# Third stage's norm three slots later, masks last on VectorE, seven pairs' rows loaded ahead

## The chip, the cores and the metric

One Trainium2 chip, eight NeuronCores. Each core takes one of the eight batch rows, so all cores run the same program on their own data and exchange nothing. The metric is the device time of the slowest core in microseconds: 1844.83 as the median of three runs (1843.41 to 1849.17). The engines of a core are TensorE (PE; its weight loads are listed as PEld), VectorE (DVE), ScalarE (ACT), GpSimd (POOL) and SyncE (SP), which here only issues DMAs.

## The reference

One decoder layer on x of 4096 positions by 1024 channels per core, in five steps:

```
proj = x @ w_in                      # queries, keys, values of two mixers
oa = rms_norm(mixer_a(qa, ka, va))   # window of 128 keys, 8 heads, sinks
ob = rms_norm(mixer_b(qb, kb, vb))   # 8 heads, distances 0, r, .., w for (128,1), (512,4), (2048,16)
h = layer_norm(ALPHA * x + concat(oa, ob) @ w_o)
u = causal_dwconv(h @ w_up)          # three taps over positions
y = layer_norm(ALPHA * h + (gelu(u_gate) * u_val) @ w_down)
```

The three patterns of mixer B are merged by their softmax denominators. D_FF is 2816, that is 22 blocks of 128 channels for the gate and 22 for the value.

## The kernel before

**Stages.** Heads are worked in pairs of two: pairs 0 to 3 are mixer A, 4 to 7 mixer B. Stage one projects x tile by tile (eight tiles of 512 positions, entries "P" of the list SEQ) and works mixer A in between. Stage two works pairs 4 to 7 one after the other; a pair has 43 units (NUB): twelve of pattern 16, then for each of eight tiles the units of patterns 1 and 4. Stage three is the norm after the mixers, the output projection and the gated MLP, tile by tile; it has its own list, ORDER.

**A unit of attention** is written out as entries of SEQ, and each engine walks the whole list in order and does its share: "S" is the score matmuls (TensorE, L579) and the exponential (ScalarE, L712) of a unit, "M" the mask, a product with a table (VectorE, L865), "V" the matmuls with values and with ones (TensorE, L610), two steps behind S. When the last V of a group of units is done, "E" evicts its sums (VectorE L875 or L886, for pattern 16 also ScalarE L727), "L" takes the reciprocal of the denominators (ScalarE), "U" multiplies (VectorE, L898) and SP stores the pair's rows of that tile to DRAM (accT_d). A V that opens a group waits for the eviction of the group two before it. "Q" is a block of the query or key projection of a later pair (TensorE L559, evicted by VectorE L854); there are 48.

**The norm of tile 0** lies inside the last pair of stage two, at the steps in FIRST_ROWS counted from LAST_PAIR: "sq" are four squares on ScalarE of the tile's mixer rows `at` (128 partitions, eight pairs, 512 positions; L676), "rms" sums them with thin matmuls (L503), "wo" are eight blocks of the output projection (L512), each added to x by VectorE (L797, L800), "ln1a" and "ln1b" the layer norm of 128 positions (statistics and scaling on VectorE, L806 to L812, then the gain and the offset on GpSimd, L961 and L963), "hb" the bf16 copy on ScalarE (L681), "tr" the transposes on TensorE (L518), which ScalarE copies out of PSUM (L687). `at` is loaded by SP in one DMA behind the last pair's store of tile 0; SP, too, walks SEQ in order, and a wait on it holds all its later DMAs. Ahead of that SP loads the output weights in eight pieces through one buffer, each freed by GpSimd, and the four 128-row pieces of x.

**Stage three.** A tile has 26 slots (PAIRS_T): 22 up pairs and four down blocks of 128 positions. An up pair is 16 matmuls into two PSUM banks (L643); ScalarE copies each bank with the middle tap's weight (L772), VectorE adds the other two taps in four operations per pair (L910 to L919), GpSimd adds the two carried columns of the last tile (L1039) and saves its own (L1043), ScalarE applies gelu (L752) and GpSimd multiplies gate and value into gT (L1027). There are three pairs of banks and three buffers `ys`: pair u waits for the convolution of pair u-3, and ScalarE's copies for the gate of pair u-3. A down block is 44 matmuls (L658); the first reads the gates in their order. GpSimd, ScalarE and VectorE each walk ORDER: at slot i GpSimd does the gate of pair i-1 and the carry of pair i, ScalarE the copies of pair i and the gelu of pair i-1, and then the side units of the slot. These are, from `side1`, the norm of the next tile and, from `side2`, the second layer norm of the tile just ended, of which the last parts fall on slots 0 and 1 of the next tile. VectorE does "rms" and "wo" ahead of the slot's convolution.

**Lines that matter here:** FIRST_ROWS L96 to L99, `step` L122, `side1` L180, `wait_pair` L618, `square` L668, `load_at` L1088, and SP's walk of SEQ L1106 to L1158.

## Time and profile before

| | value |
|---|---|
| span of the profiled execution, slowest core | 1845.0 us |
| its own time | 1846.5 us |
| other cores | 1827.2 to 1844.0 us |
| median of the runs | 1844.83 us |
| TensorE busy | 1644.5 us, 89% |
| VectorE, ScalarE, GpSimd busy | 60%, 44%, 36% |
| chain that ended last, by engine | TensorE 62%, issue 9%, GpSimd 9%, VectorE 7%, DMA 7%, ScalarE 4% |
| mean granted TensorE clock | 0.955 of full speed |

A busy TensorE is not TensorE at its peak, as matmuls overlap; the idle time ahead of an instruction, and what released it, say more. An engine name with a line number is a group of instructions written at that line of the kernel. All the times below are from the start of the span of the slowest core. Stage one ends near 290, stage two near 718; a tile of stage three takes about 144.

### The profile page before, as it was taken

Reading aid. Unit: us, or ns where it says so; the run is one execution under the profiler, and the core shown is the slowest. Engines: PE = TensorE matmul, PEld = TensorE weight load, DVE = VectorE, ACT = ScalarE, POOL = GpSimd, SP = SyncE. Lnnn points to the kernel's source line nnn. Section 1 sums busy time; section 2 is a strip of 40 time slices with the busy share of each in tenths; the row PEclk is TensorE's granted clock in tenths of the full one; section 3 lists DMA queues with packets and bytes.
Section 4 is the critical chain, followed back from the end, with each engine's and each line's share of the span. In section 5 each row is a group of like instructions: output and inputs, shape, how many; then the busy total and the mean of one; then the engine's idle time right before and its main releaser. Section 6 shows DMA issues by size and latency. Waiting matters only on the chain.

```text
span 1845.0 us, 33733 instructions; the slowest of 8 cores (1827.2 to 1845.0 us)
## 1 busy us (share of the span) xinstructions
PE 1644.5 (89%) x11056; PEld 801.9 (43%) x11056; DVE 1098.4 (60%) x1665; ACT 804.1 (44%) x1063; POOL 669.6 (36%) x971
## 2 busy tenths in 40 slices
PE   3799998889889866999999899899899899899997
PEld 1344444554545534444444344344344344344443
DVE  0344444665656565874774783783683694594773
ACT  0355555565656645452451451451442442343350
POOL 1000000000000223465573573573673673663634
PEclk9899998999989688999899899899999999999999
DMA  9477965866765523951540541540441441331321
GB/s 144 89 140 134 149 147 141 186 156 148 179 148 141 158 78 88 244 171 54 176 138 27 179 143 41 177 144 35 160 149 54 154 158 47 137 138 69 137 92 46
DMA packets 100091, 235.08 MB, mean 127 GB/s; under 512 B 22352, under 2 KB 70608, under 8 KB 84432
## 3 DMA queue, kind: packets, MB, share of 16 engines
q1 hardware_dynamic: 72432, 199.37, 33.2%
q0 software_dynamic: 27488, 33.56, 13.3%
q8 instruction: 92, 1.51, 0.3%
q14 instruction: 79, 0.65, 0.1%
HBM read 228.70 MB, written 49.28 MB: 151 GB/s over the span
## 4 chain that ended last, share of the span: by engine, by line
PE 62%; issue 9%; POOL 9%; DVE 7%; DMA 7%; ACT 4%; SPq 1%; another core or an unknown queue 0%; DVEq 0%; ACTq 0%; POOLq 0%
PE pall L643 18%; PE pall L658 16%; PE pall L610 5%; PE pall L544 5%; PE pall L512 5%; PE pall L559 4%; PE pall L579 4%; POOL sb_xr L961 4%; POOL sb_xr L963 2%; PE pall L539 2%; DMA sb_w_in_bf<-w_in 2%; ACT sb_pt L712 2%; DMA sb_wo<-w_o 2%; DMA sb_xb<-x_d 1%; POOL sb_gT L1027 1%
## 5 line engine op out<-in xcount | busy, mean ns | idle before, releaser
L643 PE MATMUL pall<-sb_hT,sb_wu 128*128 128x512 bf16 x2816 | 636.5, 385 | 8.4 <-DVE sb_ys L919 6.5
L772 ACT ACTIVATE sb_ys<-pall,sb_cst 128x512 f32<-128x512 f32 x352 | 254.3, 774 | 451.4 <-PE pall L643 445.6
L643 PEld LDWEIGHTS pall<-sb_hT,sb_wu 128*128 128x128 bf16 x2816 | 277.0, 99 | 344.9 <-issue 28.4
L712 ACT ACTIVATE sb_pt<-pall 128x1024 bf16<-128x1024 f32 (+1 forms) x236 | 237.4, 1016 | 192.2 <-PE pall L579 190.1
L658 PE MATMUL pall<-sb_wd,sb_gT 128*128 128x512 bf16 x1408 | 305.2, 379 | 0.0
L1027 POOL TENSOR_TENSOR sb_gT<-sb_ys 128x512 bf16<-128x512 f32 x176 | 192.1, 1091 | 127.2 <-ACT sb_ys L752 127.1
L658 PEld LDWEIGHTS pall<-sb_wd,sb_gT 128*128 128x128 bf16 x1408 | 137.5, 98 | 164.5
L865 DVE TENSOR_TENSOR sb_pt<-sb_pt,sb_tabB 128x1024 bf16<-128x1024 bf16 (+1 forms) x172 | 122.1, 710 | 137.9 <-ACT sb_pt L712 137.5
L752 ACT ACTIVATE sb_ys<-sb_ys 128x512 f32<-128x512 f32 x176 | 110.8, 629 | 191.3 <-POOL sb_ys L1039 188.9
L961 POOL TENSOR_TENSOR sb_xr<-sb_xr,sb_gb 128x1024 f32<-128x1024 f32 x64 | 151.2, 2363 | 94.5 <-DVE sb_xr L812 93.4
L910 DVE SCALAR_TENSOR_TENSOR sb_ys<-pall,sb_cst,sb_ys 128x512 f32<-128x512 f32 x176 | 130.9, 744 | 84.4 <-ACT sb_ys L772 84.2
L610 PE MATMUL pall<-sb_pt,sb_ones 128*64 128x128 bf16 (+1 forms) x1488 | 166.2, 280 | 0.0
L926 DVE SCALAR_TENSOR_TENSOR sb_xr<-sb_xr,pall 128x512 f32<-128x512 f32 x64 | 41.2, 683 | 200.0 <-PE pall L658 200.0
L963 POOL TENSOR_TENSOR sb_xr<-sb_xr,sb_gb 128x1024 f32<-128x1024 f32 x64 | 150.5, 2351 | 9.2
L610 PE MATMUL pall<-sb_pt,sb_vB 128*64 128x128 bf16 (+1 forms) x1176 | 132.5, 288 | 23.3 <-DVE sb_acc L875 8.1
L579 PE MATMUL pall<-sb_bqk 64*128 64x128 bf16 (+1 forms) x1176 | 120.4, 326 | 18.5 <-ACT sb_hT L687 6.5
L913 DVE SCALAR_TENSOR_TENSOR sb_ys<-pall,sb_cst,sb_ys 128x512 f32<-128x512 f32 x176 | 130.8, 743 | 0.0
L916 DVE SCALAR_TENSOR_TENSOR sb_ys<-pall,sb_cst,sb_ys 128x512 f32<-128x512 f32 x176 | 130.4, 741 | 0.0
L919 DVE SCALAR_TENSOR_TENSOR sb_ys<-pall,sb_cst,sb_ys 128x512 f32<-128x512 f32 x176 | 130.3, 740 | 0.0
L512 PE MATMUL pall<-sb_wo_bf,sb_at 128*128 128x512 bf16 x512 | 120.9, 379 | 7.4 <-DVE sb_xr L800 7.4
L544 PE MATMUL pall<-sb_xb,sb_w_in_bf 128*128 128x512 bf16 x448 | 107.9, 388 | 5.1 <-DMA sb_w_in_bf<-w_in 5.1
L610 PEld LDWEIGHTS pall<-sb_pt,sb_vB 128*64 128x64 bf16 x1176 | 79.7, 133 | 71.3 <-issue 71.2
(75 smaller groups left out, 1566.8 us busy)
## 6 DMA issues: line engine op xcount, KB each, us to landing
sb_wu<-wup_d SPq DMA_DIRECT2D x88, 1024.0 KB, 6.0
sb_xb<-x_d SPq DMA_DIRECT2D x24, 1024.0 KB, 7.3
sb_xr<-x SPq DMA_DIRECT2D x32, 512.0 KB, 7.4
y<-sb_xr SPq DMA_DIRECT2D x31, 512.0 KB, 2.7
wup_d<-w_up POOLq DMA_DIRECT2D x11, 1024.0 KB, 21.7
sb_xb<-xT POOLq DMA_DIRECT2D x8, 1024.0 KB, 17.8
x_d<-sb_xb SPq DMA_DIRECT2D x8, 1024.0 KB, 6.4
accT_d<-sb_oT SPq DMA_DIRECT2D x64, 128.0 KB, 5.1
```

Source lines behind the costliest of these rows:

```text
L512: mm = pe.matmul(pall[:, bank + kc // 4, :], lhsT=at[:, kc, s * 128:(s + 1) * 128], rhs=wo_bf[:, kc, h * 512:(h + 1) * 512], start=kc % 4 ...
L544: mm = pe.matmul(out, lhsT=w_in_bf[:, kc, w0:w0 + 128], rhs=xt[:, kc, :], start=kc == 0, stop=kc == 7)
L579: mm = pe.matmul(pall[:, SLOT_BANK[("S", i)] + h, col0:col0 + nq], lhsT=kk, rhs=qq, start=True, stop=True)
L610: mm = pe.matmul(pall[h * 64:h * 64 + 64, out_bank(g) + what, o0:o0 + ostep * (nq - 1) + 1:ostep], lhsT=w, rhs=pt[i % NPT][:, h, col0:col0 ...
L643: mm = pe.matmul(pall[:, pair_banks(u)[half], :], lhsT=wu[k % NWU][:, kc, off + half * 128:off + half * 128 + 128], rhs=hT[t % 2][:, kc, : ...
L658: mm = pe.matmul(pall[:, pair_banks(u)[h], :], lhsT=gT[:, j, i * 128:(i + 1) * 128], rhs=wd[:, j, h * 512:(h + 1) * 512], start=j == 0, st ...
L712: act.activation(out=pt[i % NPT][:, :, lo:512], in_=pall[:, SLOT_BANK[("S", i)]:SLOT_BANK[("S", i)] + 2, lo:512], func=AF.Exp, scale=0.125 ...
L772: act.activation(out=ys[n % NY][:, half, 0:TT], in_=pall[:, pair_banks(PAIRS_T * t + i)[half], :], func=AF.Identity, scale=col(C_CW + cc * ...
L910: dve.scalar_tensor_tensor(out=yt[:, 0, 1:TT + 1], in0=u0, scalar=col(cw0 + 1), in1=yt[:, 0, 1:TT + 1], op0=ALU.mult, op1=ALU.add).then_in ...
L961: pool.tensor_tensor(out=part, in0=part, in1=gains[w][:, c0:D], op=ALU.mult).then_inc(zg_done[w], 1)
L963: pool.tensor_tensor(out=part, in0=part, in1=offsets[w][:, c0:D], op=ALU.add).then_inc(zb_done[w], 1)
L1027: pool.tensor_tensor(out=gT[:, j, :], in0=yt[:, 0, 0:TT], in1=yt[:, 1, 0:TT], op=ALU.mult)
```

## The change

Five edits: (1) in stage three the norm of the next tile starts at slot 1 instead of 0, its row sums move from slot 4 to 7, the output projection from 6 to 9, "hb" from 13 to 15 and "tr" from 15 to 18, and so on by two slots for each 128 rows; (2) the same units of tile 0 in the last pair move by one or two steps; (3) in the list SEQ the mask of a unit comes after the V, E, L, U and Q entries of its step instead of behind its S; (4) `at` of tile 0 is loaded in two DMAs, pairs 0 to 6 at step 7 of the last pair with the loads of x behind it, pair 7 behind the last store, with a semaphore of its own that only the fourth square waits for; (5) the first two loads of up weights move from step 20 to behind pair 7's load.

```diff
--- before.py
+++ after.py
@@ -94,9 +94,9 @@
 NQ = 3 * 2 * NTT
 LAST_PAIR = NA + 3 * NUB
 FIRST_ROWS = [(LAST_PAIR + at, kind, i) for at, kind, i in
-              [(24 + i // 2, "sq", i) for i in range(4)] + [(26, "rms", 0)] + [(28 + i, "wo", i) for i in range(8)] +
-              [(30 + 2 * s, "ln1a", s) for s in range(4)] + [(31 + 2 * s, "ln1b", s) for s in range(4)] +
-              [(34 + 2 * s, "hb", s) for s in range(4)] + [(36 + 2 * s, "tr", s) for s in range(4)]]
+              [(25 + i // 2, "sq", i) for i in range(4)] + [(28, "rms", 0)] + [(30 + i, "wo", i) for i in range(8)] +
+              [(32 + 2 * s, "ln1a", s) for s in range(4)] + [(33 + 2 * s, "ln1b", s) for s in range(4)] +
+              [(36 + 2 * s, "hb", s) for s in range(4)] + [(38 + 2 * s, "tr", s) for s in range(4)]]
 Q_AFTER = [NA + NUB * (k // 16) + (1 if k >= 16 else -3) + 5 * (k % 16) // 2 for k in range(NQ)]
 
 
@@ -123,7 +123,6 @@
         lag = 1 if u < NA - 4 else 2
         if u < len(UNITS):
             seq.append(("S", u))
-            seq.append(("M", u))
         while state["v"] <= min(u - lag, len(UNITS) - 1):
             v = state["v"]
             seq.append(("V", v))
@@ -146,10 +145,13 @@
         for u in range(NA):
             if a_after[u] == n:
                 step(u)
+                seq.append(("M", u))
     first = sum(1 for n in a_after if n < NP)
     for u in range(first, len(UNITS) + 6):
         step(u)
         seq.extend(("Q", k) for k in range(NQ) if Q_AFTER[k] == u)
+        if u < len(UNITS):
+            seq.append(("M", u))
         seq.extend((kind, i) for at, kind, i in FIRST_ROWS if at == u)
     return seq
 
@@ -178,10 +180,10 @@
 
 
     def side1(t):
-        out = [(i, ("sq", t, i)) for i in range(4)] + [(4, ("rms", t, 0))]
+        out = [(1 + i, ("sq", t, i)) for i in range(4)] + [(7, ("rms", t, 0))]
         for s in range(NSUB):
-            out += [(6 + 2 * s, ("wo", t, 2 * s)), (7 + 2 * s, ("wo", t, 2 * s + 1)), (8 + 2 * s, ("ln1a", t, s)),
-                    (9 + 2 * s, ("ln1b", t, s)), (13 + 2 * s, ("hb", t, s)), (15 + 2 * s, ("tr", t, s))]
+            out += [(9 + 2 * s, ("wo", t, 2 * s)), (10 + 2 * s, ("wo", t, 2 * s + 1)), (11 + 2 * s, ("ln1a", t, s)),
+                    (12 + 2 * s, ("ln1b", t, s)), (15 + 2 * s, ("hb", t, s)), (18 + 2 * s, ("tr", t, s))]
         return out
 
     def side2(t):
@@ -367,6 +369,7 @@
         wo_scaled = sem("wo_scaled")
 
         at_in = sem("at_in")
+        at7_in = sem("at7_in")
         x_in = [sem(f"x_in{s}") for s in range(NSUB)]
         gb_in = sem("gb_in")
         wd_in = sem("wd_in")
@@ -673,6 +676,8 @@
                     act.wait_ge(mask_done, LAST_PAIR)
                     act.wait_ge(score_mm, LAST_PAIR)
                     act.wait_ge(qk_mm, NQ)
+                    if i == 3:
+                        act.wait_ge(at7_in, 16)
                 act.activation(out=sq[:, 2 * i:2 * i + 2, :], in_=at[:, 2 * i:2 * i + 2, :], func=AF.Square).then_inc(sq_done, 1)
 
             def cast_rows(t, i):
@@ -1088,9 +1093,6 @@
             def load_at(t):
                 if t > 0:
                     sp.wait_ge(wo_mm, 8 * t)
-                else:
-                    sp.wait_ge(score_mm, LAST_PAIR)
-                    sp.wait_ge(qk_mm, NQ)
                 sp.dma_start(out=at[:], in_=accT_v[:, :, t * TT:(t + 1) * TT]).then_inc(at_in, 16)
 
             def load_x(t, s):
@@ -1130,16 +1132,15 @@
                     load_values(2 if i == NA else 3)
                 elif kind == "Q" and i % 2 == 1 and i // 2 + NTT + 2 < 4 * NTT:
                     reload_x(i // 2 + NTT + 2)
-                elif kind == "S" and i == LAST_PAIR + 12:
+                elif kind == "S" and i == LAST_PAIR + 7:
                     sp.wait_ge(score_mm, LAST_PAIR)
                     sp.wait_ge(mask_done, LAST_PAIR)
+                    sp.wait_ge(qk_mm, NQ)
+                    for k in range(4):
+                        sp.wait_ge(oT_out[k], 16 * ((stored - 1 - k) // 4 + 1))
+                    sp.dma_start(out=at[:, 0:7, :], in_=accT_v[:, 0:7, 0:TT]).then_inc(at_in, 16)
                     for s in range(NSUB):
                         load_x(0, s)
-                elif kind == "S" and i == LAST_PAIR + 20:
-                    sp.wait_ge(wup_cast, 16 * 11)
-                    sp.wait_ge(pv_mm, LAST_PAIR + 12)
-                    for k in range(2):
-                        load_wu(k)
                 elif kind == "S" and i == LAST_PAIR - 3:
                     sp.dma_start(out=gb[:], in_=gb_d).then_inc(gb_in, 16)
                 elif kind == "S" and LAST_PAIR - 2 <= i < LAST_PAIR + 6:
@@ -1152,10 +1153,15 @@
                     p, _what, t, _c, _u0, _u1 = GROUPS[i]
                     sp.wait_ge(oT_done, n + 1)
                     sp.dma_start(out=accT_d[p][:, t * TT:(t + 1) * TT], in_=oT[n % 4][:]).then_inc(oT_out[n % 4], 16)
+                    stored = n + 1
                     if (p, t) == (7, 0):
                         for k in range(4):
                             sp.wait_ge(oT_out[k], 16 * ((n - k) // 4 + 1))
-                        load_at(0)
+                        sp.dma_start(out=at[:, 7, :], in_=accT_v[:, 7, 0:TT]).then_inc(at7_in, 16)
+                        sp.wait_ge(wup_cast, 16 * 11)
+                        sp.wait_ge(pv_mm, LAST_PAIR + 12)
+                        for k in range(2):
+                            load_wu(k)
 
             attention_over(sp)
```

## Rows read from the trace of the kernel before

**Rows 1.** Waits of TensorE, tiles 1 to 6: who waited for whom, us, times, longest.
```profile
PE pall L503 <- ACT sb_sqhb L676: 44.8, 6, 7.5
PE pall L518 <- ACT sb_sqhb L681: 19.5, 12, 1.9
```

**Rows 2.** Timeline of TensorE in one tile: start, us, line, tiles, [idle before <-releaser].
```profile
1142.98 17.43 PE L643 MATMUL pall<-sb_hT,sb_wu 128*128 128x512 bf16 x80
1167.88 0.99 PE L503 MATMUL pall<-sb_ones,sb_sqhb 128*128 128x1 bf16 x32 [7.46 <-ACT sb_sqhb L676]
1168.73 9.07 PE L643 MATMUL pall<-sb_hT,sb_wu 128*128 128x512 bf16 x32
...
1231.67 0.61 PE L518 MATMUL pall<-sb_ident,sb_sqhb 128*128 128x128 bf16 x8 [1.62 <-ACT sb_sqhb L681]
1232.11 7.07 PE L643 MATMUL pall<-sb_hT,sb_wu 128*128 128x512 bf16 x32
```

**Rows 3.** Windows: length, busy time by engine, granted TensorE clock, DMA share, GB/s.
```profile
1169.00:1173.00 4.00, 4.00 (x11) 1.46 (x10) 2.83 (x5) 0.59 (x2) 1.91 (x5) 0.52 0.92 331
1232.00:1239.00 7.00, 7.00 (x37) 3.15 (x34) 5.37 (x8) 3.29 (x7) 6.31 (x7) 1.00 0.34 133
602.00:617.00 15.00, 13.87 (x158) 8.76 (x160) 9.50 (x13) 10.60 (x12) 3.29 (x3) 0.50 0.61 185
```

**Rows 4.** Timeline of ScalarE in the same tile.
```profile
1166.16 0.63 ACT L752 ACTIVATE sb_ys<-sb_ys 128x512 f32<-128x512 f32 x1 [3.47 <-POOL sb_ys L1039]
...
1167.64 1.43 ACT L772 ACTIVATE sb_ys<-pall,sb_cst 128x512 f32<-128x512 f32 x2
...
1229.57 1.01 ACT L687 ACTIVATE sb_hT<-pall 128x1024 bf16<-128x1024 bf16 x1
```

**Rows 5.** Timeline of GpSimd in the same tile.
```profile
1162.47 2.35 POOL L963 TENSOR_TENSOR sb_xr<-sb_xr,sb_gb 128x1024 f32<-128x1024 f32 x1
...
1245.82 1.09 POOL L1027 TENSOR_TENSOR sb_gT<-sb_ys 128x512 bf16<-128x512 f32 x1 [0.67 <-ACT sb_ys L752]
```

**Rows 6.** Waits of TensorE in the second stage, 275 to 545 us.
```profile
PE pall L610 <- DVE sb_acc L875: 6.3, 4, 2.1
...
PE pall L610 <- DVE sb_oT L898: 4.4, 3, 2.7
PE pall L610 <- DVE sb_osum L886: 3.3, 2, 1.7
...
PE pall L610 <- DVE sb_pt L865: 2.1, 5, 0.5
```

**Rows 7.** Timeline of SP's queue around the last pair's first store.
```profile
634.86 1.91 SPq L1099 DMA_DIRECT2D sb_xr<-x  x4
636.87 0.51 SPq L1154 DMA_DIRECT2D accT_d<-sb_oT  x1
645.64 0.38 SPq L1094 DMA_DIRECT2D sb_at<-accT_d  x1
```

**Rows 8.** Timeline of ScalarE: the squares of tile 0 and of tile 1.
```profile
651.28 2.00 ACT L676 ACTIVATE sb_sqhb<-sb_at 128x1024 bf16<-128x1024 bf16 x2 [11.86 <-DMA sb_at<-accT_d]
...
731.35 1.06 ACT L676 ACTIVATE sb_sqhb<-sb_at 128x1024 bf16<-128x1024 bf16 x1 [8.04 <-DMA sb_at<-accT_d]
```

**Rows 9.** Timeline of TensorE, norm of tile 0 and start of the third stage.
```profile
656.23 0.99 PE L503 MATMUL pall<-sb_ones,sb_sqhb 128*128 128x1 bf16 x32 [14.11 <-ACT sb_sqhb L676]
...
661.42 1.90 PE L512 MATMUL pall<-sb_wo_bf,sb_at 128*128 128x512 bf16 x8
...
736.06 5.21 PE L643 MATMUL pall<-sb_hT,sb_wu 128*128 128x512 bf16 x16 [3.72 <-DVE sb_ys L919]
```

**Rows 10.** Timeline of VectorE in the tile of rows 2: last operation of pairs 2 and 3.
```profile
1161.53 0.73 DVE L919 SCALAR_TENSOR_TENSOR sb_ys<-pall,sb_cst,sb_ys 128x512 f32<-128x512 f32 x1
...
1164.16 0.73 DVE L919 SCALAR_TENSOR_TENSOR sb_ys<-pall,sb_cst,sb_ys 128x512 f32<-128x512 f32 x1
```

**Rows 11.** DMA issues, 586 to 600 us: queue, count, KB each, us to landing.
```profile
accT_d<-sb_oT SPq DMA_DIRECT2D x1, 128.0 KB, 2.3
```

## The prediction

> **What bounds the kernel now.** I read the page first: TensorE is busy for 89% of the span and heads the chain of waits (62%), so only time in which TensorE stands still, or runs at its lower clock, can be won. The list of waits then says where it stands. In the six middle tiles of the third stage only two things stop it [rows 1]: the row-sum matmuls ("rms", L503) wait for ScalarE's squares once a tile, 7.5 us, and the transposes ("tr", L518) wait for the bf16 copy of the rows ("hb") twice, 3.3 us a tile. The timeline of one tile shows the first of them [rows 2]: five up pairs end at 1160.4, "rms" starts at 1167.88, and the next two pairs take 9.07 instead of the 7.07 that two pairs take later, because the granted clock was 0.52 there, near the lower of its two levels, 1.2 GHz [rows 3]. The other timelines show why [rows 4, 5]: ScalarE's gelu of pair 2 waits 3.47 us for GpSimd's carry addition, which is queued behind the last tile's gain and offset (L963 ends at 1164.8); the last square comes behind that gelu. In the second stage TensorE waits for VectorE's evictions [rows 6]; where the last pair of heads meets the norm of tile 0 it waits 14.11 us for one load [rows 7 to 9].
>
> **The change, part by part.** Durations are of the profiled execution: span 1845.0, its own time 1846.5, which is 1.7 above the median of the runs, 1844.8.
>
> *Tiles 1 to 6, start of the tile.* Squares go from slots 0-3 to 1-4 and "rms" from 4 to 7. The wait of 7.46 and the 2.0 of low clock go: 9.5. What is late next is the convolution, since an up pair needs the banks of the pair three before it. Pair 5 needs the convolution of pair 2, which ends at 1162.3 [rows 10]: TensorE, free at 1160.4, waits 1.9 and ends pair 5 at 1165.8. Pair 6 needs that of pair 3, ended at 1164.9 [rows 10]: no wait, done at 1169.2. Pair 7 needs that of pair 4. ScalarE's two copies of pair 4 start at 1167.64 [rows 4] and keep their place, for one square still sits ahead of them; the first takes 0.7 (half of 1.43), its signal some 0.25, and the four operations of a pair 2.6, as the step between VectorE's rows says [rows 10], with 0.1 for the last to end: 1171.3, a wait of 2.1. Pair 7 ends at 1174.8. The last square stands behind the copies' end at 1169.1, one gelu (0.6) and its own 1.0 (half of 2.00 [rows 8]): 1170.7, so "rms" waits for nothing. Thus 4.0 of the 9.5 come back and 5.5 are won. Bounds: 9.5, if both waits were hidden; 2, if GpSimd's queue held up one more pair by 3.5 as in [rows 4].
>
> *Tiles 1 to 6, end of the tile.* "hb" to "tr" grows from two slots to three, so the 3.3 us go. But the eight output-projection blocks and the four gain-and-offset passes end three slots nearer to the down blocks. Shifting the rows by three slots, today's pair 18 plays the new pair 21. Its gate (L1027) runs from 1245.82 to 1246.9 [rows 5]; an "hb" copy that sits ahead of its gelu on ScalarE today moves behind, which gives 0.9 back: 1246.0. The first down block starts when that pair ends, at 1234.6 (1232.11 plus 3.5, less 1.0 by the shorter wait ahead of it) [rows 2], and reads its last gate after 42 matmuls at 0.216 (17.43 over 80, [rows 2]), at 1243.7: a new wait of 2.3. The second transpose still waits 0.6: the first one's copy out of PSUM ends at 1230.6 [rows 4], behind a gelu that GpSimd holds up, and TensorE is free at 1230.05 [rows 2]. So 2.9 of 3.3 come back; 0.4 is won. Bounds: a loss of 3 (the down block waits 3.5 more, as the gelu of pair 2 does today [rows 4]), a gain of 3.3.
>
> Sum for six tiles: 6 x 5.9 = 35. What is queued behind the moved steps: SP's load of a later tile's rows waits at slot 16 for the last projection block, now in that slot too; the next entry, a weight load, waits for pair 17 anyway, so it costs nothing. The squares need the last tile's transposes, now at slot 24 of 26: a whole down block lies between.
>
> *Tile 0.* Here ScalarE's first square, in slot 0, waits 8.04 us for its load until 731.35 [rows 8], with pair 1's copies behind it; TensorE then waits 3.72 and runs a pair in 5.21 instead of 3.5 [rows 2, 9]. From slot 1 on, pair 1 is copied before the wait, and pair 4 starts without one: 5.4. The weight loads, asked for sooner on a crowded queue, may take some of it; I take 5, between 0 and 5.4.
>
> *Norm of tile 0 in the last pair.* Today SP issues four loads of x from 634.86 on, then a store at 636.87, waits for it, and issues the load of all eight pairs' rows at 645.64 [rows 7]; the squares start at 651.28 [rows 8], "rms" at 656.23 [rows 9]. Afterwards seven pairs' rows (0.9 MB) and x go out together ahead of that store; the new waits for earlier stores hold SP by little, as the latest of these went out 6 us before. x and the store, 2.1 MB, took until just before 645.6, some 9 us behind half a MB of weights; 0.9 MB more adds 3 by that rate. The eighth pair's load then starts near 648.5 and lands in 2.3, like a lone transfer of 128 KB [rows 11]: 650.8, hardly before today's 651.3. But only one square then stands before "rms" instead of four squares and two exponentials, so it starts near 653.0, 3.2 earlier; and two more units (4.3 us, the time from the end of "rms" to the first projection block [rows 9]) are done before the wait, not after it. The wait of 14.1 shrinks to 6.6: 7.5 won. Bounds: 14.1, and a loss of 3, if the last row lands later by that much. The weight loads behind it are used 60 us later.
>
> *Masks last on VectorE.* Evictions of closed groups ("E", "U") no longer wait behind the mask of the newest unit, whose exponential is not there yet. TensorE's waits for them are 6.3 + 4.4 + 3.3 = 14.0 up to 545 [rows 6]. Later ones gain nothing: there the chain of output-weight loads, and not TensorE, sets when the rows come. Of the 14 I take 11, about 80%: where I followed it in the timeline the eviction moves up by 1.4 to 1.7, a mask and the wait for its exponential, against waits of 1.4 to 2.7. Against it: in the 48 steps with a query/key projection the mask now waits behind that projection's eviction. The two units until its use cover that, by about 0.4 us as I lay the steps out. Below: all 48 lose 0.4, minus 19. Above: all 14. I take 2 lost of that kind, as today's waits for masks are 2.1 in all [rows 6]: 9 won. In the first stage a unit comes with every third of two projection blocks and TensorE waits for no mask: nothing there.
>
> Sum: 35 + 5 + 7.5 + 9 = 56.5, so 1846.5 - 56.5 = 1790.0 for an execution like the profiled one, and 1788 at the median.
>
> **Clock.** A wait doesn't only cost itself. In the second stage from 602 to 617, between short matmuls and just behind three waits, the granted clock was 0.50 [rows 3]; in the third stage a wait of 1.62 was followed by a clock of 1.00 [rows 2, 3]. My sum takes the second row for the new waits of 0.6 to 2.3, as they lie between the same long runs of matmuls. The Trainium skill, "TensorE: Matmul & The Clock Gate", section "A second HAM failure mode: psum-queue depth-cycling", says that brief idling between groups of matmuls, often enough, makes the clock swing and costs throughput between the bursts. That rule speaks against the change, which puts four short waits in the place of one long; by it the first of the two rows would hold, and the time would be that of rival 4.
>
> **Rivals.**
> 1. *The wait only moves.* GpSimd and VectorE carry the backlog of the last tile whatever the order, so most of the wait of "rms" comes back at pairs 5 to 8. For it: 4.0 come back by my own count. Against: GpSimd's backlog ends at 1164.8 [rows 5], well before pair 7. If 2 a tile are won instead of 5.9: 1788 + 23 = 1811.
> 2. *The early rows do nothing.* The store that gates the eighth pair queues behind 2.9 MB, and the wait of 14.1 ends later by as much as it starts later. For it: 8.8 us from store to next issue [rows 7] against 2.3 for a lone one. Price: the 7.5, so 1796.
> 3. *Masks last loses.* Masks behind the projections cost 0.4 in 48 steps, 19, against 11 won: 8 lost instead of 9 won, 1805.
> 4. *Slower: the clock.* Each of the four new short waits of a tile draws a stretch at 1.2 GHz like that from 602 to 617: 7.5 us lost each. At four in six tiles that is 180 against the 56.5: about 1968; it decides from 1.3 such stretches a tile on (56.5 / 6 / 7.5). Against it: the twelve waits for "hb", of which [rows 3] shows one, cost no clock.
>
> **How the numbers follow.** The forecast has 0.58, rival 1 0.15, rival 2 0.15, rival 3 0.08, rival 4 0.04. Low end: all 14 of the evictions (5 more), 2 us more a tile (12) and half of what is left at the last pair (3), 20 in all, near 1768; I give 1766. High end: rival 1, or 2 and 3 together (1813): 1814. About 0.3%, 5.5 us, is what a measurement of this kernel can tell from no change. Rivals 1 to 3 stay below 1839, so faster has 0.95, the same 0.01, slower 0.04.
>
> **What would show it.** Right: the wait of L503 for L676 in the middle tiles is near 0, that of L518 below 1 a tile; new waits stand at L643 for L919, about 4 a tile, and at L658 for the gates, about 2; a tile's period falls by about 6. In the last pair the wait at L503 is 5 to 8; in the second stage the waits for L875, L886 and L898 fall to a fifth and that for L865 grows by 2. Wrong: a clock well under that of before in the middle tiles, a wait at L643 or L658 above 5 a tile, or masks that TensorE waits for more than 10 us in all.

## The result, and the profile after

Before: 1844.7 us, median of four executions. After: 1780.3 us, ratio 0.963 (95% interval 0.960 to 0.966), so 62 to 74 us faster. (One of the four after, 1996 us, fell on a die at a lower clock and is in the median, not in the ratio; without it they are 1776.6 to 1783.8.) The forecast was 1788, 56.5 less than before. The gain is 68 by the ratio, and 70 by the spans (mean of eight cores 1837.3 before, 1767.4 after). The profiled execution after took 1776.6, with a span of 1775.1.

Where it went, from the timelines of TensorE, as means over the eight cores (us); the columns of single parts are experiments told below:

| stretch | before | after | masks last alone | side slots alone | last pair's rows alone |
|---|---|---|---|---|---|
| start to last projection | 271.3 | 265.7 | 263.2 | 269.1 | 270.0 |
| first to last query/key projection | 297.9 | 276.4 | 274.5 | 293.4 | 295.1 |
| from there to the norm of tile 0 | 74.9 | 68.8 | 73.0 | 74.7 | 70.4 |
| norm to first up pair | 62.6 | 58.2 | 62.9 | 62.6 | 57.7 |
| first up pair to first down block | 98.0 | 94.3 | 98.4 | 94.9 | 97.9 |
| that to the last tile's first down block | 977.6 | 948.7 | 977.8 | 949.6 | 977.6 |

A column can be read to some 2 us in the first row and 4 in the second: kernels with the same order of masks spread from 269.1 to 271.3 and from 293.4 to 297.9. Forecast against measured, in the prediction's terms: six tiles 35 against 30 (28.9 in the table, and the 0.9 that follows); tile 0 5 against 2.8 (3.7 in the table, less 0.9 of transposes that moved from its up pairs into its down blocks); last pair 7.5 against 10.5; masks 9 against 27. Two terms were too large, one somewhat too small, and one was a third of what came. These errors have opposite signs, so it is in part luck that the sum came within some 12 us of the gain.

The third stage after, waits of TensorE from 840 to 1700 us, to be held against [rows 1] (engine, line waited at, releaser: us in total, times, longest):

```profile
PE pall L646 <- DVE sb_ys L924: 15.5, 12, 2.0
PE pall L661 <- POOL sb_ys L1035: 12.6, 6, 2.1
PE pall L521 <- ACT sb_hT L692: 2.7, 6, 0.5
PE pall L646 <- DMA sb_wu<-wup_d: 0.6, 1, 0.6
```

The norm's wait (L506) is off the list, and the 64.3 us of [rows 1] have become 31.4. One tile after, timeline of TensorE (start, duration, line, tiles, idle time before and releaser), against [rows 2]:

```profile
952.97 17.43 PE L646 MATMUL pall<-sb_hT,sb_wu 128*128 128x512 bf16 x80
972.39 8.75 PE L646 MATMUL pall<-sb_hT,sb_wu 128*128 128x512 bf16 x32 [1.99 <-DVE sb_ys L924]
981.36 3.61 PE L646 MATMUL pall<-sb_hT,sb_wu 128*128 128x512 bf16 x16 [0.22 <-DVE sb_ys L924]
984.81 0.94 PE L506 MATMUL pall<-sb_ones,sb_sqhb 128*128 128x1 bf16 x32
...
1045.37 0.61 PE L521 MATMUL pall<-sb_ident,sb_sqhb 128*128 128x128 bf16 x8 [0.45 <-ACT sb_hT L692]
...
1060.68 0.59 PE L661 MATMUL pall<-sb_wd,sb_gT 128*128 128x512 bf16 x2 [2.15 <-POOL sb_ys L1035]
1061.11 0.61 PE L521 MATMUL pall<-sb_ident,sb_sqhb 128*128 128x128 bf16 x8
1061.56 19.16 PE L661 MATMUL pall<-sb_wd,sb_gT 128*128 128x512 bf16 x88
...
1615.12 20.84 PE L661 MATMUL pall<-sb_wd,sb_gT 128*128 128x512 bf16 x88
```

Pair 5 waits 1.99 (forecast 1.9), pair 7 0.22 (forecast 2.1), the second transpose 0.45 (0.6), the first down block 2.15 (2.3). What the sum had not is in two durations: pairs 5 and 6 take 8.75 where two pairs take 7.07, and the same 88 matmuls of the down blocks take 19.16 in one tile and 20.84 in another. The windows over these places show the granted clock (PEclk, the third number from the end of a row):

```profile
970.00:980.00 10.00, 8.01 (x30) 3.18 (x29) 6.39 (x11) 6.54 (x10) 7.73 (x11) 0.83 0.82 231
1060.00:1070.00 10.00, 9.32 (x50) 4.52 (x51) 1.28 (x2) 1.02 (x1) 0.54 (x2) 1.00 0.01 2
1612.00:1622.00 10.00, 7.86 (x36) 3.46 (x36) 1.28 (x2) 1.65 (x2) 1.32 (x3) 0.83 0.00 0
```

After the same wait of 2.15 the clock stayed at 1.00 in the one tile and fell in the other. Over all cores the middle periods (from a tile's first down block to the next tile's, five on each core) come in two sizes, 137.6 and 139.2, with the longer one in 18 of 40. The down blocks of the sixth tile, which belong to the period of the last one, are longer by as much on five of the eight cores: 23 of 48 in all, 0.8 us a tile on the mean.

Behind pair 5's wait the clock doesn't always fall either, and where it stays up, pair 7 waits as forecast. The same execution on core 0, a tile's pairs 5 and 6, pair 7 and the norm, and the window over the first of them:

```profile
1109.03 7.07 PE L646 MATMUL pall<-sb_hT,sb_wu 128*128 128x512 bf16 x31 [1.99 <-DVE sb_ys L924]
1118.01 3.61 PE L646 MATMUL pall<-sb_hT,sb_wu 128*128 128x512 bf16 x16 [1.92 <-DVE sb_ys L924]
1121.46 0.94 PE L506 MATMUL pall<-sb_ones,sb_sqhb 128*128 128x1 bf16 x32
```

```profile
1107.00:1117.00 10.00, 7.06 (x32) 3.06 (x32) 6.39 (x10) 6.53 (x10) 7.73 (x11) 1.00 0.71 231
```

Of the 48 such places (six tiles on eight cores) the clock stayed at 1.00 in 18, with 1.8 to 1.9 of waiting up to pair 7 (in three of them partly for weights), and fell in 30, with 0.2. The norm starts 31.8 to 31.9 us behind the tile's first up pair in all 48. So pair 7's wait for the convolution of pair 4 sets that moment in either case, and the lower clock at pairs 5 and 6 only uses up time that would have been waited.

The second stage, 274 to 545 us, against [rows 6]:

```profile
PE pall L613 <- DVE sb_pt L870: 5.7, 13, 0.8
PE pall L613 <- ACT sb_acc L732: 1.9, 3, 0.7
PE pall L613 <- DVE sb_oT L903: 1.4, 2, 1.1
```

Of the 14.0 us of waits for VectorE's acc, oT and osum 1.4 is left; 1.9 of waits for ScalarE's evictions of acc (L732) are new, and the waits for masks grew from 2.1 to 5.7.

### The profile page after: what moved, and what is told of

The parts are those of the page before. It is cut to its first block, busy times and chain, and to the rows that moved or that the text cites. A ratio compares the mean times of both kernels' runs of the same rounds, so it can differ in the third digit from the quotient of the medians.

```text
span 1775.1 us, 33738 instructions; the slowest of 8 cores (1760.9 to 1775.1 us)
## 1 busy us (share of the span) xinstructions
PE 1640.2 (92%) x11056; PEld 796.7 (45%) x11056; DVE 1100.1 (62%) x1665; ACT 807.5 (45%) x1063; POOL 667.0 (38%) x971
## 4 chain that ended last, share of the span: by engine, by line
PE 67%; POOL 10%; issue 8%; DVE 5%; DMA 5%; ACT 3%; SPq 1%; another core or an unknown queue 1%; POOLq 0%; DVEq 0%; ACTq 0%
PE pall L646 20%; PE pall L661 14%; PE pall L613 7%; PE pall L515 6%; PE pall L547 6%; PE pall L582 5%; PE pall L562 5%; POOL sb_xr L966 4%; PE pall L542 3%; POOL sb_gT L1032 2%; DMA sb_w_in_bf<-w_in 2%; POOL sb_xr L968 2%; DMA sb_xb<-x_d 2%; DVE sb_pt L870 1%; DVE sb_ys L924 1%
## 5 line engine op out<-in xcount | busy, mean ns | idle before, releaser
L646 PE MATMUL pall<-sb_hT,sb_wu 128*128 128x512 bf16 x2816 | 634.1, 383 | 22.4 <-DVE sb_ys L924 17.5
L661 PE MATMUL pall<-sb_wd,sb_gT 128*128 128x512 bf16 x1408 | 313.4, 383 | 12.8 <-POOL sb_ys L1035 12.6
L924 DVE SCALAR_TENSOR_TENSOR sb_ys<-pall,sb_cst,sb_ys 128x512 f32<-128x512 f32 x176 | 130.5, 741 | 0.0
L613 PEld LDWEIGHTS pall<-sb_pt,sb_vB 128*64 128x64 bf16 x1176 | 78.2, 130 | 64.3 <-issue 64.2
```

Of the source, the lines that this page charges most:

```text
L613: mm = pe.matmul(pall[h * 64:h * 64 + 64, out_bank(g) + what, o0:o0 + ostep * (nq - 1) + 1:ostep], lhsT=w, rhs=pt[i % NPT][:, h, col0:col0 ...
L646: mm = pe.matmul(pall[:, pair_banks(u)[half], :], lhsT=wu[k % NWU][:, kc, off + half * 128:off + half * 128 + 128], rhs=hT[t % 2][:, kc, : ...
L661: mm = pe.matmul(pall[:, pair_banks(u)[h], :], lhsT=gT[:, j, i * 128:(i + 1) * 128], rhs=wd[:, j, h * 512:(h + 1) * 512], start=j == 0, st ...
L924: dve.scalar_tensor_tensor(out=yt[:, 1, 2:TT + 2], in0=u1, scalar=col(cw1), in1=yt[:, 1, 2:TT + 2], op0=ALU.mult, op1=ALU.add).then_inc(co ...
```

## The experiments

Each ratio is to the kernel before, from runs on the same chip.

**Masks last, alone** (the place of "M" in the order, nothing else).

```diff
     seq.append(("S", u))
-    seq.append(("M", u))
...
     step(u)
     seq.extend(("Q", k) for k in range(NQ) if Q_AFTER[k] == u)
+    seq.append(("M", u))
```

> The kernel before, with only the place of the masks on VectorE changed. The prediction on record: 9 us faster (11 of the 14 us of waits for evictions in the second stage, less 2 by later masks), 1836; its rival 3: 8 slower, 1853. Theory from the two traces (A): the waits for oT, acc and osum in the second stage (14.0) go, the few tenths of standing still per group in the first stage (3.8 in five windows of 40 us) go too, and with fewer stops the granted clock of the second stage rises from .94 to .97, so that first projection to last is 4 to 6 us shorter in stage one and 21 shorter in stage two: 25 to 27 faster, 1818 to 1820. Theory B: the 21 of stage two belong mostly to the loads that were moved (rows of seven pairs) and not to the masks: then 10 to 15 faster here, and the rest in the run that moves the rows alone.

Measured: ratio 0.985 (0.983 to 0.987), 27 us; theory A. TensorE's waits in the second stage are as in the whole change (L612 is the line of the values, L867 the mask, L900 oT):

```profile
PE pall L612 <- DVE sb_pt L867: 5.1, 12, 0.8
...
PE pall L612 <- DVE sb_oT L900: 1.4, 2, 1.1
```

The rest is clock and the first stage. Windows of the first and the second stage, of the kernel before and then of the one with only the masks moved:

```profile
60.00:260.00 200.00, 196.18 (x1576) 95.21 (x1572) 83.14 (x126) 102.07 (x139) 9.02 (x11) 0.99 0.69 126
300.00:550.00 250.00, 222.51 (x2454) 123.81 (x2454) 147.71 (x219) 144.77 (x163) 7.23 (x9) 0.94 0.71 161
```

```profile
300.00:550.00 250.00, 230.50 (x2668) 132.87 (x2707) 160.32 (x243) 158.40 (x179) 8.11 (x10) 0.97 0.77 170
```

From 300 to 550 us the granted clock went from 0.94 to 0.97. Where TensorE sets the pace, 0.03 of 250 us is an estimate of 7.5 us (the means of the eight cores are 0.94 and 0.98, which would give 10). TensorE's waits in this stage, without those for x, fell from 22.4 us before to 9.3 in the whole change: 12.6 fewer for VectorE's acc, oT and osum, 2.3 fewer for bqk, 1.8 fewer for scores behind ScalarE, 1.9 fewer of two small kinds, 3.6 more for masks and 1.9 more for ScalarE's acc, 13.1 in all. With the 7.5 that is 20.6 of the 21.5 between the table's columns before and after (23.4 with the masks alone). That the clock rose because the waits went is argued, not shown: no run changed the one without the other.

**Masks last in the first stage only.**

```diff
-def step(u):
+def step(u, m=False):
     seq.append(("S", u))
-    seq.append(("M", u))
+    if m: seq.append(("M", u))     # second stage: as before
...
     step(u)                        # first stage, between projections
+    seq.append(("M", u))
...
-    step(u)                        # second stage
+    step(u, True)
```

> The kernel before, with the masks last on VectorE in the first stage only, where units go with projection blocks; the second stage as before. The prediction on record: 0. Theory A: 4 us faster (the 3.8 of short stops in 60 to 260 us, which the trace of before puts down to oT and to issue), perhaps 5.6 with the first tile; the end of the last projection comes at 266 instead of 271. Rival: the last projection comes earlier, but what follows waits for the same loads, so that the time is the same within 2 us.

Measured: ratio 0.9985 (0.9972 to 0.9997), 3 us; the last projection at 264.1. So the first stage had something to win, which the prediction put at nothing. In the kernel before TensorE stood still for 3.8 us between 60 and 260 us (200.00 less 196.18 in the row above), in stops of 0.2 to 0.7 that the list of waits gives to oT and to "issue". With the masks last six of the eight cores have 200.00 busy there, and two 197.4, where 27 and 28 fewer matmuls than weight loads are recorded. The 5.6 of the table and these 3.8 differ by no more than the table's spread.

**Masks ahead of the projections' evictions** (on the changed kernel).

```diff
     step(u)
+    seq.append(("M", u))
     seq.extend(("Q", k) for k in range(NQ) if Q_AFTER[k] == u)
-    seq.append(("M", u))
```

> The changed kernel with each mask of the second stage ahead of the evictions of query/key projections, but still behind those of closed groups. The prediction counted 2 us lost by masks that come behind such an eviction, and its rival 3 up to 19. In the changed kernel TensorE waits 5.7 us for masks in the second stage, against 2.1 before. Theory A: these 3.6 come from that order, so the time falls by 3 to 4 us (ratio to before 0.961 instead of 0.963). Rival B: the evictions of the projections come later instead, and the next projection, or the score that takes its bank, waits: the same time or up to 10 us slower.

Measured: 0.9626 (0.9605 to 0.9647), no difference from 0.9629 that these runs can tell, though theory A's 0.961 lies within the interval too. By the trace A's mechanism is right: in the second stage TensorE's waits for masks are 1.5 us instead of 5.7. Whether the time gained by that is more than nothing stays open.

**Side slots of the third stage, alone.**

```diff
-  (i, "sq"), (4, "rms"), (6 + 2*s, "wo"), (7 + 2*s, "wo"), (8 + 2*s, "ln1a"), (9 + 2*s, "ln1b"), (13 + 2*s, "hb"), (15 + 2*s, "tr")
+  (1 + i, "sq"), (7, "rms"), (9 + 2*s, "wo"), (10 + 2*s, "wo"), (11 + 2*s, "ln1a"), (12 + 2*s, "ln1b"), (15 + 2*s, "hb"), (18 + 2*s, "tr")
```

> The kernel before, with only the slots of the third stage's side work changed (squares 1 to 4, norm 7, the rest three later). The prediction on record: 40 us faster (35 in six tiles, 5 in tile 0), 1805; its rival 1: 6 x 2 + 5 = 17 faster, 1828. Theory from the two traces: the period of a tile falls by 5.4 and tile 0 wins about 2, so 32 to 34 faster, 1811 to 1813. If the three parts need each other (the early rows let the side work start on time), less than 28 here.

Measured: 0.985 (0.983 to 0.988), 27 us by the times and 31 by the table. The forecast's 40 is out of the interval, rival 1's 17 too.

**Rows of the last pair, alone; and the slots without the early rows.** The second run has only this; the first has the change's loads on SP as well (seven pairs' rows and x ahead, the eighth's behind its store).

```diff
-  (24 + i // 2, "sq", i), (26, "rms", 0), (28 + i, "wo", i), (30 + 2*s, "ln1a", s), ...
+  (25 + i // 2, "sq", i), (28, "rms", 0), (30 + i, "wo", i), (32 + 2*s, "ln1a", s), ...
```

> The kernel before, with only the first norm's later slots in the last pair of heads and the load of seven pairs' rows ahead of the last store. The prediction on record: 7.5 us faster, 1837; its rival 2: 0. Theory from the two traces (milestones: 6.1 from the end of the projections of queries and keys to the norm, 3.3 from there to the first up pair): 9.4 faster, 1835. Theory B of the run on the masks alone: 15 to 20 faster, 1825 to 1830.

Measured: 0.9957 (0.9939 to 0.9976), 7.9 us.

> The kernel before, with only the later slots of tile 0's norm in the last pair of heads (squares 25, 25, 26, 26, norm 28, and so on); all loads as before, one load for the rows of all eight pairs. With the early rows as well it was 7.9 us faster (4.4 to 11). The prediction split its 7.5 into 3.2 (norm starts sooner because only one square stands before it) and 4.3 (two more units are done before the wait). Theory A: the 4.3 come by the slots alone, the rest by the early rows: 4 us faster, ratio 0.9977. Rival B (rival 2 of the prediction, the early rows do nothing): all of it here, ratio 0.9957. Theory C: the slots alone win nothing, as the load is issued late in any case and the units done in the wait only move: ratio 1.000.

Measured: 0.998 (0.9964 to 0.9996), 3.7 us, theory A. Together with the run above: the slots win 3.7, the early rows 4.2; forecast 4.3 and 3.2. The intervals of the two runs overlap, so the times alone don't rule out rival 2 (the rows do nothing); the timelines do: from the last query/key projection to the first up pair lie 137.5 us before, 135.6 with the slots alone and 128.1 with the rows as well (means of eight cores). With the slots alone the wait doesn't stand at the norm: it moved to a score behind the exponentials that queue behind the squares, here in TensorE's list from 575 to 715 us; then the same list of the changed kernel, to 690:

```profile
PE pall L579 <- ACT sb_pt L712: 12.2, 3, 10.6
...
PE pall L503 <- ACT sb_pt L712: 1.4, 1, 1.4
```

```profile
PE pall L582 <- ACT sb_pt L717: 5.0, 1, 5.0
PE pall L506 <- ACT sb_pt L717: 5.0, 1, 5.0
```

The three parts alone give 0.985 x 0.985 x 0.9957 = 0.966 (the product of the ratios as measured), at the upper end of the interval of the whole change (0.960 to 0.966): within what these runs tell, they add, and none needs another.

**GpSimd's gain and offset on 64 of 1024 columns** (changed kernel; that part of both norms is left out).

```diff
-  c0 = 512 if kind == "ln2b" and (t, i) == LAST else 0
+  c0 = D - 64
```

> The changed kernel with GpSimd's gain and offset of both layer norms done on 64 of 1024 columns: that part of the output is left out. What it tells: which of the third stage's new waits hang on GpSimd. The forecast's reading: the wait at pair 7 (2.1) and the one of the first down block (2.3) come from GpSimd's queue, the one at pair 5 (1.9) from VectorE's. Theory A: the first two go with the low clock behind the second: 6 x (2 + 2.1 + 1) = 31 us less, ratio to before 0.946; the wait of the up pairs for L924 falls from 15.5 to about 11 in six tiles, that for the gates to 0. Rival B: VectorE's own four operations a pair set both waits at pairs 5 and 7: only the gates' wait and its clock go, 19 us, ratio 0.953, with L924 unchanged.

Measured: 0.932 (0.930 to 0.934), some 57 us below the changed kernel: more than either theory. All six periods are 130.4 us, and TensorE never stands, nor leaves its upper clock (the changed kernel's row for the same window second):

```profile
840.00:1640.00 800.00, 800.00 (x3992) 370.72 (x3991) 571.20 (x892) 339.73 (x479) 291.01 (x734) 1.00 0.36 127
```

```profile
840.00:1640.00 800.00, 770.49 (x3810) 351.39 (x3808) 547.42 (x843) 323.27 (x455) 457.06 (x703) 0.99 0.36 122
```

So the wait of pair 5, which I put on VectorE's own backlog, hangs on GpSimd as well: the releaser in the list (L924) is the last link, and what made it late stands one engine further back. The last section shows the link: ahead of pair 2's convolution VectorE's normalising pass stands 1.96 us for GpSimd's reciprocal root (`sb_rs`), and then takes 1.53 where it takes 0.81 elsewhere. The run shortens both, GpSimd's queue and that pass, and does not tell how much belongs to each.

**Output projection and what follows one slot sooner** (changed kernel).

```diff
-  (9 + 2*s, "wo"), (10 + 2*s, "wo"), (11 + 2*s, "ln1a"), (12 + 2*s, "ln1b"), (15 + 2*s, "hb"), (18 + 2*s, "tr")
+  (8 + 2*s, "wo"), (9 + 2*s, "wo"), (10 + 2*s, "ln1a"), (11 + 2*s, "ln1b"), (14 + 2*s, "hb"), (17 + 2*s, "tr")
```

> The changed kernel with the third stage's output-projection blocks, norms, copies and transposes one slot sooner (wo from 8, hb from 14, tr from 17); squares and the row sums (slot 7) stay. In the changed kernel the four down blocks take 42.2 us a tile against 38.1 before: 0.9 of transposes that moved in, 2.1 of wait for the last gate, and in some tiles 1.6 of low clock behind that wait; the forecast had 2.3 of wait and no clock. Theory A: one slot of 3.45 us covers the wait of 2.1, so it goes with the low clock behind it: the down blocks take 39, a tile's period 135, and six tiles give 6 x 3.2 = 19 us: ratio to before 0.953 instead of 0.963 (1755 where before is 1841). Rival B: the blocks only meet VectorE's and GpSimd's backlog of the last tile sooner, and the waits at pairs 5 and 7 (2.9 a tile) grow by as much: ratio 0.963.

Measured: 0.9597 (0.9581 to 0.9614), 1767.5 us: the fastest kernel that leaves nothing out, about 6 us below the changed one, though the intervals overlap. The wait for the gate went, with its clock: the period with the last up phase fell from 121.9 to 118.0, and the down blocks run at full speed (but for one tile on one core). But in the middle tiles the transposes now wait, so that a period is 137.3 instead of 138.3. Its waits from 840 to 1700 us, and one tile:

```profile
PE pall L646 <- DVE sb_ys L924: 19.9, 12, 2.0
PE pall L521 <- ACT sb_hT L692: 14.4, 12, 1.9
```

```profile
1185.17 0.61 PE L521 MATMUL pall<-sb_ident,sb_sqhb 128*128 128x128 bf16 x8 [1.88 <-ACT sb_hT L692]
1185.62 19.16 PE L661 MATMUL pall<-sb_wd,sb_gT 128*128 128x512 bf16 x88
```

ScalarE ahead of that transpose:

```profile
1183.38 0.63 ACT L757 ACTIVATE sb_ys<-sb_ys 128x512 f32<-128x512 f32 x1 [3.48 <-POOL sb_ys L1044]
1183.91 1.01 ACT L692 ACTIVATE sb_hT<-pall 128x1024 bf16<-128x1024 bf16 x1
```

Neither A (19) nor B (0): the gate's wait goes and a third of the gain is kept, the rest moves to the copies on ScalarE behind a gelu that waits for GpSimd.

**The offset one slot behind the gain** (GpSimd's order alone).

```diff
   pool.tensor_tensor(out=part, in0=part, in1=gains[w][:, c0:D], op=ALU.mult)
-  pool.tensor_tensor(out=part, in0=part, in1=offsets[w][:, c0:D], op=ALU.add)
+  late.append((kind, t, i))        # added after the next pair's gate and carry
```

On the kernel before:

> The kernel before, with GpSimd's offset addition one slot behind its gain and nothing else. In the kernel before, the norm waits 7.5 us a tile for ScalarE's squares, of which 3.5 is the gelu of pair 2 waiting for GpSimd's carry behind gain and offset, and the transposes wait 3.3. Theory A (GpSimd's queue is the common cause): 2.4 of the 3.5 and 2 of the 3.3 go, and a part of the 2.0 of low clock: 6 x 4 to 6 = 24 to 36 us faster, ratio 0.981 to 0.987, nearly what the later slots won (0.985). Rival B: the place of the squares on ScalarE behind four pairs' gelus sets the norm's wait: at most 10 us faster, ratio 0.995 or more.

Measured: 0.9894 (0.9871 to 0.9917), 19.5 us, between A and B. Its waits from 840 to 1700 us against [rows 1]:

```profile
PE pall L503 <- ACT sb_sqhb L676: 36.6, 6, 6.1
...
PE pall L518 <- ACT sb_sqhb L681: 1.7, 6, 0.3
```

The transposes' 19.5 us are nearly gone, the norm's 44.8 are 36.6. So the waits for "hb" were GpSimd's queue. The larger part of the norm's wait outlives the split; the later slots took all of it away.

On the changed kernel:

> The changed kernel with GpSimd's offset addition of both layer norms in the third stage one slot behind its gain (after the next pair's gate and carry) instead of right behind it: no work is left out. With these two passes cut to 64 columns all waits of TensorE in the third stage's middle tiles went (period 130.4 instead of 137.8). Theory A: what costs is how long one carry is held up in GpSimd's queue, 4.7 us behind gain and offset; now it is 2.4, so that the waits at pairs 5 and 7 (2.9 a tile) and at the first down block (2.1, and its clock) mostly go: a period of 132 to 133, 30 to 35 us less than the changed kernel, ratio to before 0.945. Rival B: it is GpSimd's whole backlog that counts, whatever its order: ratio 0.963, like the changed kernel.

Measured: 0.963 (0.961 to 0.965), no gain; and with the blocks one slot sooner as well:

> The kernel of the offset one slot later, with the output-projection blocks, norms and transposes one slot sooner as well (as in the run where they came one slot sooner: that won 6 us, since the gate's wait went, 3.9 in the last period, but the second and third transposes then waited 2.4 a tile for the copy out of PSUM behind a gelu that waits for GpSimd). Theory A: if the split frees GpSimd's queue, neither wait is left and both kernels take the same time within 4 us, ratio 0.944. Rival B: half of the gates' wait outlives the split; then this one is 6 us or more faster than the other.

Measured: 0.962 (0.960 to 0.964). By the times it is rival B of the first run, and neither theory of the second (the two kernels take the same time, but not at 0.944). By the trace it is not GpSimd's backlog: the old waits are small, apart from two single ones, and a new one took their place (32.3 us in all, with one row of 1.8 not shown, where the changed kernel has 31.4). TensorE, 840 to 1700 us, kernel with the offset later, then the place in one tile, then SP's queue there:

```profile
PE pall L646 <- DMA sb_wu<-wup_d: 16.6, 5, 4.3
PE pall L646 <- DVE sb_ys L924: 4.6, 6, 0.8
PE pall L646 <- DVE sb_ys L921: 4.5, 1, 4.5
PE pall L646 <- DVE sb_ys L915: 3.0, 1, 3.0
PE pall L661 <- POOL sb_ys L1042: 1.8, 6, 0.6
```

```profile
980.37 9.51 PE L646 MATMUL pall<-sb_hT,sb_wu 128*128 128x512 bf16 x32 [4.31 <-DMA sb_wu<-wup_d]
```

```profile
952.24 20.52 SPq L1200 DMA_DIRECT2D y<-sb_xr  x3
972.85 0.38 SPq L1120 DMA_DIRECT2D sb_wu<-wup_d  x1
```

SP issues the stores of y and the weight loads in one order, and a store waits for the offset. The later offset holds the third store, and with it the weights queued behind it, until 972.85; in the changed kernel the same load goes out at 967.49, at a like point of the tile (up pairs from 952.97 there, 954.20 here). I had listed GpSimd, VectorE and ScalarE behind the moved step, and not the queue that waits for its result. The same split with the stores one slot later as well was not run, and stays open.

**Weights ahead of rows in tile 0** (SP's queue, changed kernel).

```diff
-            load_at(1)
             load_wu(2)
+            load_at(1)
```

> The changed kernel with SP's load of tile 0's third block of up weights ahead of its load of the next tile's attention rows. In the changed kernel TensorE waits 2.75 us for those weights at pair 4 of tile 0; the forecast's 5 us for tile 0 came to 3.6. Theory A: the weights land about 3 us sooner, the wait goes, the squares start one to three us later without anyone waiting: 2 to 3 us faster than the changed kernel. Rival B: the rows come later by as much, ScalarE stands at the first square with pair 3's copies behind it, and a pair waits for those: no change within 1 us.

Measured: 0.9709 (0.9694 to 0.9724), 15 us slower than the changed kernel: worse than B. ScalarE's first square then stands 16.18 us for its rows, and TensorE behind the copies that queue after it:

```profile
706.96 1.06 ACT L681 ACTIVATE sb_sqhb<-sb_at 128x1024 bf16<-128x1024 bf16 x1 [16.18 <-DMA sb_at<-accT_d]
```

```profile
711.67 13.09 PE L646 MATMUL pall<-sb_hT,sb_wu 128*128 128x512 bf16 x48 [13.80 <-DVE sb_ys L924]
```

In the changed kernel the rows go out at 684.99 and the square waits 1.15 to 693.39; here they go out at 682.83, 0.42 behind the weights, and take 24.0 us from issue to landing instead of 8.3. Both loads are 1 MB, which alone doesn't give that. The down weights load on another queue meanwhile (2 x 2.8 MB, 54 us to landing here); which transfer holds which was not tested.

## Why the prediction was right, and where it was not

*Start of a tile.* The wait of the norm went (9.5 with its clock), as forecast, and 3.9 came back where 4.0 were forecast. The term that decides, pair 7's wait for the convolution of pair 4, was right. What the forecast had wrong on the way to it is the clock, which I had set to nothing behind waits of 0.6 to 2.3: it fell behind pair 5's wait in 30 of 48 tiles, and pairs 5 and 6 then ran 1.7 longer. It cost nothing here, as pair 7's wait shrank by as much.

*End of a tile.* The waits for "hb" went (3.3); 2.15 at the gate and 0.45 at a transpose came, against 2.3 and 0.6. Here the clock that I had set to nothing is the step that failed: 1.6 to 1.7 behind the gate's wait in 23 of 48 tiles, with no later wait to take it up, 0.8 on the mean. That is some 5 us in six tiles, which gave 30 instead of 35. That is the ground rival 4 stood on: brief stops do draw the lower clock, but at 1.6 to 1.7 us each and not 7.5, about one in a tile on the mean, and fewer than half of those cost time. The Trainium skill, "TensorE: Matmul & The Clock Gate", section "A second HAM failure mode: psum-queue depth-cycling", says that frequent brief idling costs throughput in that way; the rows agree in kind (PEclk 0.83 behind two of the waits, 1.00 behind two others), but the clock's mean over the run rose, from 0.957 and 0.955 to 0.969 on both dies.

*Tile 0.* Forecast 5, came 2.8: the wait at pair 4 now is for weights (2.75 in the trace after), as I had allowed for in the bounds, but not in the value.

*Last pair.* 7.5 forecast; 7.9 by the run, 10.5 by the whole change's milestones (1.6 of these come with the masks alone as well). The load of the eighth pair's rows went out 10.5 us behind its store (606.25 to 616.72), where 8.8 lay between in [rows 7] and some 12 were forecast. The wait was forecast as one of 6.6 at the norm, and is two of 5.0, at a score and at the norm. The forecast had no wait for the seven pairs' rows, but these, asked for at 603.02, hold ScalarE's first squares for 4.29 us, and the exponentials queued behind the squares delay the units that were meant to fill the time (ScalarE after):

```profile
611.33 2.00 ACT L681 ACTIVATE sb_sqhb<-sb_at 128x1024 bf16<-128x1024 bf16 x2 [4.29 <-DMA sb_at<-accT_d]
...
619.88 1.06 ACT L681 ACTIVATE sb_sqhb<-sb_at 128x1024 bf16<-128x1024 bf16 x1 [3.44 <-DMA sb_at<-accT_d]
```

So less was won at that place than forecast: with the rows alone TensorE waits 9.5 there (5.4 at the norm, 4.1 at scores for exponentials), where before it waited 15.1 (14.1 and 1.0). The rest came from waits that the forecast doesn't name: those of scores for the copied transposes fell from 6.5 to 0.7, while those for masks grew from 2.1 to 6.8. That the 7.5 was met is in part luck.

*Masks.* The largest error: 9 forecast, 27 came. The waits for evictions and masks were near (12.6 of 14 gone for 11; 3.6 more for masks against 2, and these do come from the order that the forecast named, as they go when the masks stand ahead of the projections' evictions). Left out were the clock of the second stage, 7.5 by estimate, the waits for bqk and scores, and the first stage, where I looked for waits on masks only and not for the many stops of 0.2 to 0.7. My test of 10 us for TensorE's waits on masks in all would have called this wrong: after, they are 19.9 over the run, of which 9.4 is one wait before 60 us. The test was set wrong: it counted the 2.1 of [rows 6] as all, and the kernel before already has 12.6 over the run, 8.5 of it in that early wait.

## What to carry to other kernels

A step moved in an order written by hand has three costs: what is queued behind it on its own engine, what waits for its result on every other queue (SP's stores and the loads behind them too), and the clock behind each short wait that it leaves, where no later wait takes that up. To find what bounds a stage, cut the suspected engine's work in one run: with GpSimd's passes short, the third stage had no wait left, which no list of last releasers could say. Where many short waits go, count the granted clock of the stretch as well; here it was, by estimate, a third of the gain of the second stage.

## What the runs showed of the hardware

VectorE's normalising pass (L817, 128x1024, float32 in SBUF) takes 0.81 us, or 1.53 when it begins while GpSimd's gate multiplication runs: on the eight cores of the changed kernel, from 720 us on, all 112 that begin so are long, and none of the 368 others is. In the changed kernel, VectorE and then GpSimd around 968 us:

```profile
961.18 0.81 DVE L817 TENSOR_SCALAR sb_xr<-sb_xr,sb_mv,sb_rs 128x1024 f32<-128x1024 f32 x1 [1.08 <-POOL sb_rs L959]
968.08 1.53 DVE L817 TENSOR_SCALAR sb_xr<-sb_xr,sb_mv,sb_rs 128x1024 f32<-128x1024 f32 x1 [1.96 <-POOL sb_rs L959]
```

```profile
967.94 1.09 POOL L1032 TENSOR_TENSOR sb_gT<-sb_ys 128x512 bf16<-128x512 f32 x1
968.97 0.10 POOL L1035 MEMSET sb_ys<- 128x4 f32 x1
969.03 0.64 POOL L1044 TENSOR_TENSOR sb_ys<-sb_ys,sb_carry 128x4 f32<-128x4 f32 x1
```

The slow pass starts 0.14 behind the gate's and ends at 969.61, some 0.6 behind the gate's end; the carry, 0.20 elsewhere, starts within the pass and takes 0.64, until just after the pass ends. The Trainium skill, "SBUF — State Buffer", section "SBUF: two separate sides", says that GpSimd and those VectorE operations that run in a two-port mode or read two inputs from SBUF hold a shared pair of ports in turn, each for a whole instruction; these rows agree. With GpSimd's passes short, the mean of L817 is 804 ns instead of 1002, and the four convolution operations, which read one operand from PSUM, keep their 741 to 744 (both means from 900 to 1600 us).
